# Four context sequences as one 1,024-column MLP tile over two PSUM banks

## The edit

In the context layers alone, all four sequences become one tile of 1,024 columns in two adjacent PSUM banks (four such pairs). A part is two groups of eight products of 512 columns, without zero columns; ScalarE's middle tap covers 1,024 columns in one instruction; VectorE's outer taps use views of 4 x 255 columns, which leave out the columns that would read across a sequence's edge. There are five tiles of 1,024 columns in place of seven of 512, silu is done in place, and its result no longer has a tile of its own. The norm has two pieces of 512 columns in place of four of 256, and the down products two windows of 512 in place of four of 256; every down product waits for the gate of the last whole tile. The latent layers keep their code.

```diff
--- before.py
+++ after.py
@@ -570,9 +570,12 @@
             if S:
                 sblocks = [[(0, 1024, "zero", "halo")], [(1024, 2048, "saved", "zero")]]
             else:
-                sblocks = [[(i * 256, (i + 1) * 256, "zero", "zero") for i in range(4)]]
+                sblocks = [[(0, TP, None, None)]]
             plans = []
             for segs in sblocks:
+                if not S:
+                    plans.append(([(t, 512, t, [], None) for t in (0, 512)], [(t, 512, t, 512) for t in (0, 512)]))
+                    continue
                 pieces, windows, off = [], [], 0
                 for (a, b, lh, rh) in segs:
                     tb = b + (1 if rh == "halo" else 0)
@@ -624,6 +627,7 @@
             o.add("ffn", st=st)
             for sbi, segs in enumerate(sblocks):
                 windows = plans[sbi][1]
+                ups = windows if S else [(0, TP, 0, TP)]
                 sb0 = segs[0][0]
                 late = None
                 lastfin = {}
@@ -631,17 +635,21 @@
                     ld = o.need(ffn[sbi]["u"][u])
                     for jj in range(2):
                         j = 2 * u + jj
-                        for wi, (c0, N, at, ln) in enumerate(windows):
+                        for wi, (c0, N, at, ln) in enumerate(ups):
                             z = o.num("z")
                             parts = []
                             for part in range(2):
                                 n = o.num("up")
-                                m, mf = o.tile("bank5", 5, ("d_up", (n, "t2")))
-                                x, xf = o.tile("zt", 7, ("g_z", z) if part == 0 else ("a_z", z))
+                                if S:
+                                    m, mf = o.tile("bank5", 5, ("d_up", (n, "t2")))
+                                    x, xf = o.tile("zt", 7, ("g_z", z) if part == 0 else ("a_z", z))
+                                else:
+                                    m, mf = o.tile("pair", 4, ("d_up", (n, "t2")))
+                                    x, xf = o.tile("zw", 5, ("g_z", z))
                                 parts.append((n, m, mf, x, xf))
                                 ld["done"] = ("p_up", n)
                                 o.add("up", n=n, st=st, ld=ld, col=part * 256 + jj * 128, jc=j + part * FC, c0=c0, N=N, ln=ln, m=m, mf=mf, x=x, xf=xf)
-                            x, xf = o.tile("zt", 7, ("g_z", z))
+                            x, xf = o.tile("zt", 7, ("g_z", z)) if S else (parts[1][3], ())
                             if late:
                                 o.add("fin", **late)
                             late = dict(z=z, st=st, j=j, at=at - sb0, ln=ln, na=parts[0][0], xa=parts[0][3], ng=parts[1][0], xg=parts[1][3], x=x, xf=xf)
@@ -658,7 +666,7 @@
                         n = o.num("dn")
                         m, mf = o.tile("bank5", 5, ("d_dn", n))
                         ld["done"] = ("p_dn", n)
-                        o.add("dn", n=n, st=st, ld=ld, co=co, at=at, ln=ln, o=at - sb0, m=m, mf=mf, z=lastfin[wi])
+                        o.add("dn", n=n, st=st, ld=ld, co=co, at=at, ln=ln, o=at - sb0, m=m, mf=mf, z=lastfin[wi if S else 0])
                         step_gens(active, 2)
                 while active:
                     step_gens(active, 1)
@@ -818,14 +826,16 @@
         b["rl"] = [ar.alloc("rl", [128, 512 if st.S else 1024], F32) for _ in range(2)]
         b["rc"] = [ar.alloc("rc", [128, 32], F32) for _ in range(2)]
         ar.top = after_qa
-        b["h2"] = ar.alloc_hi("h2", [128, KC, 1026 if st.S else 1032], BF16)
+        b["h2"] = ar.alloc_hi("h2", [128, KC, 1026 if st.S else TP], BF16)
+        h2_at = ar.hi
         b["fB"], b["fF"] = [], []
         for _ in range(2):
             b["fB"].append(ar.alloc_hi("fB", [128, 512], BF16))
             b["fF"].append(ar.alloc_hi("fF", [128, 512], F32))
         ar.top = union
         b["actT"] = ar.alloc("actT", [128, FC, 1024], BF16)
-        b["zt"] = [ar.alloc("zt", [128, 512], F32) for _ in range(7)]
+        ar.hi = h2_at
+        b["zt"] = [ar.alloc("zt", [128, 512 if st.S else TP], F32) for _ in range(7 if st.S else 5)]
 
     def bank(i):
         return psall[:, i, :]
@@ -865,6 +875,15 @@
 
     def bank5(m):
         return psall[:, m % 5, :]
+
+    def pair(m):
+        return flat[:, 1024 * (m % 4):1024 * (m % 4) + 1024]
+
+    def zt(st, x):
+        return buf[(st.grp, st.L)]["zt"][x % (7 if st.S else 5)]
+
+    def by_seq(t):
+        return t.rearrange("p (s n) -> p s n", s=4)
 
     def ring_sig(ld):
         return sg[f"m_r{ld['i'] % NSLOT}"]
@@ -1115,7 +1134,12 @@
                 for name, key in s["mf"]:
                     pe.wait_ge(sg[name], key)
                 sv = wslot(ld)
-                group(bank5(s["m"])[:, 0:N], [(sv[:, kc, s["col"]:s["col"] + 128], b["h2"][:, kc, s["c0"]:s["c0"] + N]) for kc in range(KC)]).then_inc(*sg["p_up"].mark(s["n"]))
+                if st.S:
+                    group(bank5(s["m"])[:, 0:N], [(sv[:, kc, s["col"]:s["col"] + 128], b["h2"][:, kc, s["c0"]:s["c0"] + N]) for kc in range(KC)]).then_inc(*sg["p_up"].mark(s["n"]))
+                else:
+                    for t in (0, 512):
+                        i = group(pair(s["m"])[:, t:t + 512], [(sv[:, kc, s["col"]:s["col"] + 128], b["h2"][:, kc, t:t + 512]) for kc in range(KC)])
+                    i.then_inc(*sg["p_up"].mark(s["n"]))
             elif k == "dn":
                 st, ld, ln = s["st"], s["ld"], s["ln"]
                 b = buf[(st.grp, st.L)]
@@ -1264,14 +1288,14 @@
                 act.wait_ge(sg["p_up"], n)
                 for name, key in s["xf"]:
                     act.wait_ge(sg[name], key)
-                ac(out=b["zt"][s["x"] % 7][:, 0:ln], in_=bank5(s["m"])[:, 1:1 + ln], func=AF.Identity,
+                ac(out=zt(st, s["x"])[:, 0:ln], in_=bank5(s["m"])[:, 1:1 + ln] if st.S else pair(s["m"]), func=AF.Identity,
                    bias=cwT[:, st.L, 3, jc:jc + 1], scale=cwT[:, st.L, 1, jc:jc + 1]).then_inc(*sg["a_up"].mark(n))
             elif k == "fin":
                 b, ln = buf[(s["st"].grp, s["st"].L)], s["ln"]
                 act.wait_ge(sg["d_up"], (s["ng"], "t2"))
                 for name, key in s["xf"]:
                     act.wait_ge(sg[name], key)
-                ac(out=b["zt"][s["x"] % 7][:, 0:ln], in_=b["zt"][s["xg"] % 7][:, 0:ln], func=AF.Silu).then_inc(*sg["a_z"].mark(s["z"]))
+                ac(out=zt(s["st"], s["x"])[:, 0:ln], in_=zt(s["st"], s["xg"])[:, 0:ln], func=AF.Silu).then_inc(*sg["a_z"].mark(s["z"]))
             elif k == "storex":
                 act.wait_ge(sg["p_sx"], (s["n"], 0))
                 if s["t"] >= 4:
@@ -1568,11 +1592,17 @@
             elif k == "up":
                 st, n, ln, jc = s["st"], s["n"], s["ln"], s["jc"]
                 b = buf[(st.grp, st.L)]
-                z, ps, d = b["zt"][s["x"] % 7][:, 0:ln], bank5(s["m"]), sg["d_up"]
+                d = sg["d_up"]
                 dve.wait_ge(sg["a_up"], n)
-                stt(out=z, in0=ps[:, 0:ln], scalar=cwT[:, st.L, 0, jc:jc + 1], in1=z, op0=ALU.mult, op1=ALU.add).then_inc(*d.mark((n, "t0")))
+                if st.S:
+                    z, ps = zt(st, s["x"])[:, 0:ln], bank5(s["m"])
+                    z0, p0, z2, p2 = z, ps[:, 0:ln], z, ps[:, 2:2 + ln]
+                else:
+                    z, ps = by_seq(zt(st, s["x"])[:]), by_seq(pair(s["m"]))
+                    z0, p0, z2, p2 = z[:, :, 1:256], ps[:, :, 0:255], z[:, :, 0:255], ps[:, :, 1:256]
+                stt(out=z0, in0=p0, scalar=cwT[:, st.L, 0, jc:jc + 1], in1=z0, op0=ALU.mult, op1=ALU.add).then_inc(*d.mark((n, "t0")))
                 dve.wait_ge(d, (n, "t0"))
-                stt(out=z, in0=ps[:, 2:2 + ln], scalar=cwT[:, st.L, 2, jc:jc + 1], in1=z, op0=ALU.mult, op1=ALU.add).then_inc(*d.mark((n, "t2")))
+                stt(out=z2, in0=p2, scalar=cwT[:, st.L, 2, jc:jc + 1], in1=z2, op0=ALU.mult, op1=ALU.add).then_inc(*d.mark((n, "t2")))
             elif k == "dn":
                 st, co, at, ln = s["st"], s["co"], s["at"], s["ln"]
                 dve.wait_ge(sg["p_dn"], s["n"])
@@ -1681,7 +1711,7 @@
                 b, ln = buf[(s["st"].grp, s["st"].L)], s["ln"]
                 pool.wait_ge(sg["a_z"], s["z"])
                 pool.wait_ge(sg["d_up"], (s["na"], "t2"))
-                g.tensor_tensor(out=b["actT"][:, s["j"], s["at"]:s["at"] + ln], in0=b["zt"][s["xa"] % 7][:, 0:ln], in1=b["zt"][s["x"] % 7][:, 0:ln], op=ALU.mult).then_inc(*sg["g_z"].mark(s["z"]))
+                g.tensor_tensor(out=b["actT"][:, s["j"], s["at"]:s["at"] + ln], in0=zt(s["st"], s["xa"])[:, 0:ln], in1=zt(s["st"], s["x"])[:, 0:ln], op=ALU.mult).then_inc(*sg["g_z"].mark(s["z"]))
 
 
     def sync_engine():
```

## The computation

```python
D_MODEL, SEQ, FFN_DIM, CONV_W = 1024, 256, 2816, 3

def conv_ffn(h, w_up, conv_w, conv_b, w_down):
    t = h.shape[1]
    z = h @ w_up                                   # 1024 -> 2 * 2816
    half = CONV_W // 2
    zp = jnp.pad(z, ((0, 0), (half, half), (0, 0)))
    zc = conv_b + sum(zp[:, i:i + t] * conv_w[i] for i in range(CONV_W))
    a, g = jnp.split(zc, 2, axis=-1)
    return (a * jax.nn.silu(g)) @ w_down           # 2816 -> 1024

# in each layer, for context (xc) and latent (xs) tokens:
xc = xc + mod_c[5] * conv_ffn(rms_norm(xc) * (1 + mod_c[4]) + mod_c[3],
                              w_up[layer], conv_w[layer], conv_b[layer], w_down[layer])
```

## Where the time went without the edit

| | before |
|---|---|
| time, median of 3 runs (us) | 3209.0 |
| lowest and highest (us) | 3207.82, 3436.63 |
| the profiled execution's time (us) | 3209.56 |
| its span, core 1, slowest of 8 (us) | 3208.0 |
| spans of the 8 cores (us) | 3190.9 to 3208.0 |
| mean granted TensorE clock, core 1 | 0.945 |
| PE busy, share of the span | 2744.0 us, 86% |
| DVE busy | 1884.1 us, 59% |
| ACT busy | 1760.3 us, 55% |
| POOL busy | 887.6 us, 28% |
| up products of the context layers | about 2400 to 2632 us (layer 0, with the norm ahead), 2941.8 to 3116.5 us (layer 1) |

### Its profile

How to read it: one execution, slowest core, us unless ns; L and a number is a source line. 1 busy time by engine, 2 the same in 40 slices (tenths; PEclk the granted TensorE clock), 3 DMA queues, 4 the chain that set the end, 5 groups by cost and what they waited for, 6 DMA issues and landing times.

```text
span 3208.0 us, 55710 instructions; the slowest of 8 cores (3190.9 to 3208.0 us)
## 1 busy us (share of the span) xinstructions
PE 2744.0 (86%) x17869; PEld 1645.9 (51%) x17869; DVE 1884.1 (59%) x3502; ACT 1760.3 (55%) x2675; POOL 887.6 (28%) x957
## 2 busy tenths in 40 slices
PE   3577999989999998868879999997856999756999
PEld 2333333346666663434435666665433777333778
DVE  5554222259739826658876965952445883355882
ACT  1455999836526606668844644631634650754660
POOL 2221000015415524343322532531011443011440
PEclk9788999999999999989999999999877999987999
DMA  8300631025575690022133566578132559031556
GB/s 169 51 6 13 93 53 27 8 33 73 63 83 68 70 85 10 1 40 41 27 53 40 76 65 79 73 76 194 27 53 27 67 60 81 27 53 19 69 56 103
DMA packets 383139, 185.63 MB, mean 58 GB/s; under 512 B 192184, under 2 KB 376456, under 8 KB 382856
## 3 DMA queue, kind: packets, MB, share of 16 engines
q0 software_dynamic: 365056, 151.01, 40.1%
q1 hardware_dynamic: 17800, 31.06, 3.0%
HBM read 317.31 MB, written 15.73 MB: 104 GB/s over the span
## 4 chain that ended last, share of the span: by engine, by line
PE 53%; DVE 16%; ACT 13%; issue 11%; DMA 3%; POOL 2%; SPq 1%; DVEq 1%; ACTq 0%; POOLq 0%
PE psall L915 40%; ACT PT L1224 9%; DVE zt L1573 6%; PE psall L1001 4%; PE psall L1074 3%; PE psall L1092 2%; DVE zt L1575 1%; PE psall L1013 1%; DMA xst<-xs 1%; DVE fF L1560 1%; PE psall L1110 1%; DVE rl L1514 1%; DVE rl L1523 1%; ACT h L1259 1%; DMA ys<-xst 1%
## 5 line engine op out<-in xcount | busy, mean ns | idle before, releaser
L915 PE MATMUL psall<-h,ring 128*128 128x258 bf16 (+2 forms) x7040 | 966.0, 295 | 19.1 <-ACT h L1259 13.2
L915 PEld LDWEIGHTS psall<-h,ring 128*128 128x128 bf16 x7040 | 663.1, 97 | 322.3 <-issue 86.4
L1267 ACT ACTIVATE zt<-psall,cwT 128x341 f32<-128x341 f32 (+2 forms) x880 | 531.4, 604 | 381.4 <-POOL actT L1684 256.5
L1224 ACT ACTIVATE PT<-psall,negB 128x1024 bf16<-128x1024 f32 (+2 forms) x464 | 587.9, 1346 | 96.5 <-PE psall L1074 87.7
L1575 DVE SCALAR_TENSOR_TENSOR zt<-psall,cwT,zt 128x341 f32<-128x341 f32 (+2 forms) x880 | 473.4, 538 | 92.9 <-DVE zt L1573 1.8
L1684 POOL TENSOR_TENSOR actT<-zt,zt 128x341 bf16<-128x341 f32 (+2 forms) x440 | 369.4, 840 | 512.0 <-ACT zt L1274 320.8
L1573 DVE SCALAR_TENSOR_TENSOR zt<-psall,cwT,zt 128x341 f32<-128x341 f32 (+2 forms) x880 | 466.1, 530 | 26.5 <-ACT zt L1267 25.7
L915 PE MATMUL psall<-actT,ring 128*128 128x341 bf16 (+2 forms) x3520 | 465.4, 294 | 1.5 <-POOL actT L1684 1.3
L915 PEld LDWEIGHTS psall<-actT,ring 128*128 128x128 bf16 x3520 | 342.5, 97 | 122.0 <-issue 3.2
L1092 PE MATMUL psall<-PT,VA 128*128 128x512 bf16 (+3 forms) x1440 | 334.0, 344 | 49.0 <-DVE QA L1528 46.0
L1579 DVE SCALAR_TENSOR_TENSOR xT<-psall,modT,xT 128x342 f32<-128x342 f32 (+1 forms) x160 | 85.9, 537 | 333.6 <-PE psall L915 333.5
(11 more groups left out here) (186 smaller groups left out, 2744.4 us busy)
## 6 DMA issues: line engine op xcount, KB each, us to landing
ring<-w_up POOLq DMA_DIRECT2D x132, 512.0 KB, 7.7
ring<-w_down POOLq DMA_DIRECT2D x48, 704.0 KB, 8.4
ring<-w_mod POOLq DMA_DIRECT2D x24, 1024.0 KB, 9.8
xst<-xs SPq DMA_DIRECT2D x16, 512.0 KB, 8.4
ys<-xst SPq DMA_DIRECT2D x16, 512.0 KB, 5.1
ring<-w_in_even POOLq DMA_DIRECT2D x4, 1024.0 KB, 18.2
ring<-w_in_odd POOLq DMA_DIRECT2D x32, 128.0 KB, 5.4
ring<-w_out_odd POOLq DMA_DIRECT2D x16, 256.0 KB, 6.3
```

The lines of the kernel that those rows point to most:

```text
L915: last = mm(out, lhsT=l, rhs=r, start=(i == 0), stop=(i == len(pairs) - 1))
L1224: ac(out=b["PT"][s["x"] % 4][:, lo:hi], in_=score_banks(st, s["p"], lo, hi), func=AF.Exp, bias=negB[:, st.L:st.L + 1], scale=0.125).then_i ...
L1267: ac(out=b["zt"][s["x"] % 7][:, 0:ln], in_=bank5(s["m"])[:, 1:1 + ln], func=AF.Identity, bias=cwT[:, st.L, 3, jc:jc + 1], scale=cwT[:, st. ...
```

## A guess before measuring

VectorE was taken to bound the context up-projection before, TensorE after. Up phases -38, norm -34, wait for the last tile +16, down products -1 sum to -57 us: 3152 us, range 3136 to 3172.

## On the chip

New time over old: 0.9836, so faster.

The kernel takes 3156.0 us (median; 3155.7 us in the profiled execution, whose slowest core spans 3154.2 us), 0.9836 of the time before, with a 95% interval of 0.9808 to 0.9865: 1.6% faster. 57 us less were forecast; the spans of core 1, slowest in both profiles, differ by 53.8 us.

The account below looks back on a forecast made before the run.

Parts of the forecast that it names:

- VectorE's passes saturate it, and TensorE paces the phase afterwards at 3.45 us for a block of one part: Context up-projection: a part takes 3.45 us instead of 3.93, gaining about 19 us a layer, 38 for two.
- The norm ahead of the MLP in half the pieces, 34 us by estimate: Output projection to first up product: half the pieces and operations, one tail of about 15 us; gains about 17 us a layer.
- The first down product waits for the last whole tile, 7.5 us a layer: Up-to-down switch, formerly gapless: TensorE waits through ScalarE, VectorE, silu and GpSimd, some 7.5 us a layer.
- This wait costs "16 for two with a little clock", and wider down products win back 1 us: Start of both down phases gives back 16 us; down products, already at 110 ns for 256 columns, gain 1 us.
- Nothing else moves: Rest of the kernel: the forecast sum, -38 - 34 + 16 - 1, has no term for it.
- The feared way to slower: Up phase: two-bank views stretch VectorE passes past 2 us, a part 4.2 us or more; about 3240 us; slower by over 2%: 0.02.

Follow-up runs that it names:

- A gap of 5.0 us: Changed kernel with the last-tile wait of a context layer's first two down groups moved behind 42 products; 3152.5 us in the profiled execution, ratio to before 0.9802.
- the kernel without the gap: Changed kernel with a context layer's first two down groups begun on blocks 0 to 19, needing only the tile two before the last; 3136.0 us, ratio to before 0.9729.

## Looking back

### Why the prediction held in its mechanisms, and what it sized wrong

The main cause of the gain: VectorE set the pace of the context layers' up phase by the number of its passes, and the change makes each pass four times as wide. For one channel block of one part, eight passes of 256 columns cost 3.92 us before, where TensorE needed 3.45; now two of 1,020 cost 2.6 us, and the phase, without the gap that now follows it, fell from 175 to 154 us a layer, 42 us in all. With the passes alone cut into four again, and the products left 512 columns wide, the up phases and the gaps behind them took 21.7 and 23.1 us more on core 1, and the kernel 3196.9 to 3206.0 us in place of 3155.7 to 3156.1. With the products alone cut to 256 columns it took 3157.1 to 3163.7 us. So neither the wide products nor the missing zero columns matter much. The second cause, nearly as large, is the norm ahead of the MLP in half the pieces, 35.7 us on core 1. The forecast was 57 us less, 3152 us, and the kernel takes 3156.0. Point by point:

- *VectorE's passes saturate it, and TensorE paces the phase afterwards at 3.45 us for a block of one part.* Right. A wide pass was forecast at 1.28 us and measured 1.280; TensorE ran at 214 ns a product, 3.42 us for 16. The gain was put at 38 us and was 42: the estimate charged 4 us a layer for a low clock at the start on top of 152 us, and the phase took 153.5 to 153.9. The slope of a pass is (1280 - 484) / (1020 - 256) = 1.04 ns a column, and its fixed cost 0.98 / 2 - 0.27 = 0.22 us on the mean of a pair: the second pass of a pair waits for the first and starts 0.58 us after it, the first of the next pair starts 0.40 us after that. The slope agrees with the Trainium skill, Vector Engine (DVE) Microarchitecture Reference, section 5.2, which states 1.0417 ns a column, measured on streams of integers, plus about 75 ns an instruction after overlap. The fixed cost here is larger than those 75 ns, and the measurement decides.
- *The norm ahead of the MLP in half the pieces, 34 us by estimate.* The direction is right and the size close: 35.7 us. With the four pieces put back alone, the stretch from the first output product to the first up product was 72 us again instead of 56.5, and the profiled kernel took 3190.8 us. On the mean of the eight cores the stretch is 73.2 us a layer before, 56.5 after, and 73.1 with the four pieces put back, so their number is the whole cause. The norm is a chain of short operations on four engines that wait for one another (32.1 us of TensorE's waits in one layer before, 19.7 after). The estimate left one tail of about 15 us; counted from the end of layer 1's last output product it is 18.9 us (2879.5 to 2898.5), so the total came closer than its parts.
- *The first down product waits for the last whole tile, 7.5 us a layer.* Right: 8.0 us, as 1.2 us of ScalarE, 2.6 of VectorE, 1.1 of silu and 2.3 of GpSimd, with the hand-overs.
- *This wait costs "16 for two with a little clock", and wider down products win back 1 us.* This is the step that failed, a term that was mis-sized: 15 us net were to be given back, and it was 19.5, of which 15.9 are the two gaps and 3.6 the down phases, which became longer instead of 1 us shorter. The low clock behind the gap was put at 1 us for both layers, and it costs 2.8 a layer on core 1. Behind the gap the granted clock of TensorE is 0.59 for the next 7 us, that is mostly 1.2 GHz in place of 2.4, and the first down group ends 7.6 us after its start where one at full clock takes 4.75; the gain of the wider products (76.2 us a phase in place of 77.1) does not cover it. With the gap filled by products that were ready, the clock stayed at 1.00 on core 1 and the kernel took 3136.0 us: the gap and its clock cost 20 us of what the change had won. The direction agrees with the Trainium skill, TensorE: Matmul & The Clock Gate, section "What's actually happening": "the default state is throttled, and activity releases the throttle."
- *Nothing else moves*, which the sum took for granted by having no term for it. On core 1 the mixer between the two context layers took 161.2 us instead of 158.2, and the start and the stores 1.6 us more. No experiment was made on it; over the eight cores that mixer's mean rose by only 1.4 us, with cores on either side, so its cause stays open.

That 53.7 us less on core 1 came so near to 57 is in part luck: the two gains were 5.8 us larger than forecast, and the losses 9.1 us larger (4.5 in the wait and the down phases, 4.6 in the stretches that were put at nothing).

The feared way to slower, wide views that stretch a VectorE pass past 2 us, did not occur: a view of 4 x 255 columns over two banks costs the same per column as a plain one, 1.04 ns.

### What to carry to other kernels

When a consumer of PSUM reaches its pace by the count of its passes, widen the passes before the products: the rate of the products (123 ns, against the 109 at which down products of 256 columns ran in the same trace) shows that TensorE is being held though it looks 100% busy. A wider tile lengthens the hand-over at the end of its phase, through every engine in turn; let the next phase begin with work that needs only older tiles, and reckon from the queue order of each engine which tile is really ready. Price such a gap with the slow clock behind it: here some 2.5 us, and about as much whether the gap was 5.0, 8.0 or 15.7 us. Shortening the gap won only its own time, closing it won the clock as well. And look at what the work that now starts earlier will wait for next: here a load of its weights, on three of eight cores.

### What the runs showed of the hardware that I had not expected

- A gap of 5.0 us and one of 8.0 us both brought the clock down: after the first the 12 us from the first down product ran at 0.79, after the second the 7 us from it at 0.59. With no gap there was no fall, although the same products followed, nor did a wait of 2.2 us for weights bring one (core 0 of the kernel without the gap: 1.00 from 2613 to 2620). The loads of weights are not what lowers it either: they run at a DMA share of 1.12 over those 7 slow us, but on that core 0 at 1.62 from 2613 to 2620, at the full clock.
- The slow products cost nearly the same behind gaps of different length. The mean of the cores for a down phase, by its products, is 78.3 and 78.5 us (layers 0 and 1) behind 5.0 us, 78.3 and 78.5 behind 8.0, and 78.5 and 78.7 behind 15.7; without a gap it is 76.1 on the cores that do not wait for weights. Single cores lie between 77.4 and 79.1 behind a gap. So cutting TensorE's gap from 8.0 to 5.0 us gained 3 us a layer and no clock, about 3 us of the kernel, and closing it gained 20.
- With VectorE's passes cut up again, the gap grew to 15.7 us: with four pairs of banks TensorE runs ahead of a slower VectorE, and its lead comes back as idle time at the end of the phase. From 2616 to 2626, inside that gap, VectorE is busy for 8.96 of the 10 us and TensorE for none:

```profile
2629.86 2.72 PE L934 MATMUL psall<-actT,ring 128*128 128x512 bf16 x6 [15.72 <-POOL actT L1719]
```
